# A fused transformer stack on one core: writing the shifted norm value in full on ScalarE, and forming its low part by a two-operand subtraction on VectorE

## The chip, the cores and the metric

The kernel runs on one core of one Trainium2 chip. The metric is the device time of one execution in microseconds, lower is better. The kernel before takes 3463.16 us in the median of three runs.

## The reference

The reference chains two small networks over 512 latent tokens and 256 context tokens of width 1024, all in float32. The first has two layers of attention and gated feed-forward parts; the second has a gated linear recurrence layer and a latent attention layer. What bears on this change is the modulated norm that stands ahead of every large projection:

```python
def rmsnorm(x, g):
    xf = x.astype(jnp.float32)
    y = xf * lax.rsqrt(jnp.mean(xf * xf, axis=-1, keepdims=True) + EPS)
    return (y * g.astype(jnp.float32)).astype(x.dtype)

def modulate(x, g, shift, scale):
    return rmsnorm(x, g) * (1 + scale) + shift
...
        a = modulate(h, norm1_g[l], sh1, sc1)
        ac = modulate(hc, norm1_g[l], csh1, csc1)
...
        h = h + g2 * swiglu(modulate(h, norm2_g[l], sh2, sc2), ffn_w_in[l], ffn_w_out[l])
```

Latent and context tokens have scales and shifts of their own. The output must agree with float32 arithmetic.

## The kernel before

**Layout.** Activations lie in SBUF with the 1024 features as eight chunks (`DC`) of 128 partitions and the tokens in the columns: 0 to 511 are the latent tokens (`LAT`), 512 to 767 the context tokens (`CTX`), `T` is 768. The residual `x` and the normed value `a` are tiles of 128 x 8 x 768. Each has a second name over the same memory, `x_r` and `a_r`, typed float32r, the type that TensorE multiplies in; what an engine writes through the second name is rounded to it.

**Products by high and low parts.** A float32 product is made of three float32r products (`split_product`, L670): high weight times high value, high weight times low value, low weight times high value. The value's high part is its rounded copy, the low part is the value minus that copy. For the normed value the high part lies in `x_r`, in place of the residual, which is spilled to DRAM beforehand where it is needed again; the low part lies in `a_r`, in place of the value itself. The weights are split by GpSimd (`split`, L569): a multiplication by one (L573) makes the high part and a subtraction (L576) the low part, in pieces of 256 columns in some stages and of 1024 in others.

**The norms.** `NORMS` (L301) lists nine; those of index 0, 1, 2, 3, 4, 5 and 7 are modulated and split (`SPLIT`, L307). Norms 0, 1, 2 and 7 cover 768 columns, done as one piece of 512 and one of 256 since the two kinds of tokens have different coefficients; norms 3 and 5 cover 512 columns, and norm 4 the 256 context columns. For each, statistics are gathered on TensorE, VectorE inverts them, ScalarE takes the root, and TensorE spreads it over the partitions of PSUM. Then the eight chunks go through three steps:

- VectorE, `norm` (L2343): L2382 multiplies `x` by the coefficient and the spread root into `a`, and adds one to the semaphore `scaled`.
- ScalarE, `shifted` (L1770): it waits for `scaled` and, in chunks 0 and 4 of a norm that spills, for the spill; L1779 adds the shift, a column of `mod`, and writes the high part to `x_r`; the semaphore is `a_high`.
- VectorE, `norm_low` (L2298): it waits for `a_high`; L2304 forms (a + shift) - high in one three-operand instruction into `a_r`; the semaphore is `a_ready`.

VectorE's order is written out by hand: scale chunk 0, scale chunk 1, low part of chunk 0, scale chunk 2, low part of chunk 1, and so on. TensorE waits for `a_ready` chunk by chunk in the first tiles of the stage that follows (`split_product`, L674).

**The stages that follow.** Norm 0 is followed by `even` (TensorE first does a group of modulation rows, then two tiles a chunk); norm 1 by the feed-forward `ffn_in(0)`, where TensorE does modulation rows (`ada_rows`, L777) before the first product and then two tiles of 768 columns a chunk; norm 2 by `odd` (three tiles a chunk, 512, 768 and 768 columns); norm 3 by `ffn_in(1)` (modulation rows, then two tiles of 512 columns a chunk). Norm 4 is done inside `ffn_in(1)`: after its turn 6 ScalarE writes eight high parts (L1826), and after turn 7 VectorE the eight low parts (L2514). Norm 5 is followed by `hgrn`: TensorE first does the context columns and then two tiles of 512 columns a chunk (`part`, L1431), with four small spreads behind chunk 1. ScalarE, `norm_bias` (L1783), copies that spread root away between chunks 3 and 4 and copies a weight tile (`hg_high`, L1794) between chunks 5 and 6. Norm 7 is followed by `mla`, four tiles a chunk (L1477). In norm 0 ScalarE writes level masks (L2269), copies a row (L1710) and then evacuates the first product (L1862).

Of the kernel before, what the change touches and what calls it, by code (L numbers as in the profile page):

```python
# [6 lines left out]
F32 = mybir.dt.float32  # L7
# [3 lines left out]
ALU = mybir.AluOpType  # L11
ACT = mybir.ActivationFunctionType
# [5 lines left out]
LAT, CTX = 512, 256  # L18
T = LAT + CTX
# [63 lines left out]
MOD = {}  # L83
# [7 lines left out]
def build(nc, streamA, streamB, streamC, x_in, ctx2_in, smalls_in, consts_in, lvl_in, sgu_in, out):  # L91
    with ExitStack() as ctx:
        def sb(name, shape, dt=F32):
            return ctx.enter_context(nc.sbuf_tensor(name, shape, dt))
# [3 lines left out]
        def sem(name):  # L98
            if name not in sems:
                sems[name] = ctx.enter_context(nc.semaphore(name))  # L100
            return sems[name]

        def both(name, shape):

            with nc.sbuf_tensor(name, shape, F32) as v:
                pass
            return v, sb(name + "_r", shape, F32R)
# [3 lines left out]
        x, x_r = both("x", [P, DC, T])  # L111
# [3 lines left out]
        a, a_r = both("a", [P, DC, T])  # L115
# [7 lines left out]
        mod = sb("mod", [P, 144, 2])  # L123
# [159 lines left out]
        def pieces(width):  # L283

            return [(0, LAT, 0)] + ([(LAT, CTX, 1)] if width == T else [])
# [10 lines left out]
        def halved(v):  # L296
# [4 lines left out]
        NORMS = [("norm1_g", 0, "sc1", "sh1", T), ("norm2_g", 0, "sc2", "sh2", T),  # L301
                 ("norm1_g", 1, "sc1", "sh1", T), ("norm2_g", 1, "sc2", "sh2", LAT),
                 ("norm_pre", 0, "sc", "sh", CTX), ("norm_pre", 0, "sc", "sh", LAT),
                 ("norm_post", 0, None, "gt", T),
                 ("norm_pre", 1, "sc", "sh", T), ("norm_post", 1, None, "gt", LAT)]
        MODULATED = [0, 1, 2, 3, 4, 5, 7]
        SPLIT = [0, 1, 2, 3, 4, 5, 7]  # L307
# [19 lines left out]
        def spans(n):  # L327

            return [(LAT, CTX, 1)] if n == 4 else pieces(NORMS[n][4])
# [1373 lines left out]
        def _(act):  # L1703
# [66 lines left out]
            def shifted(n, c):  # L1770

                m = MODULATED.index(n)
                shift = MOD[NORMS[n][3], NORMS[n][1]]
                if n in SPILL and c % 4 == 0:
                    act.wait_ge(x_out[c // 4], 16 * (SPILLS.index(n) + 1))
                act.wait_ge(sem("scaled"), DC * m + c + 1)
                for t0, tn, v in spans(n):
                    t = slice(t0, t0 + tn)
                    last = nc.scalar.activation((x_r if n in SPLIT else a)[:, c, t], a[:, c, t], ACT.Identity,  # L1779
                                                bias=mod[:, shift + c, v:v + 1])  # L1780
                last.then_inc(sem("a_high" if n in SPLIT else "a_ready"), 1)

            def norm_bias(n):  # L1783

                if n in MODULATED:
                    for c in range(DC):
                        shifted(n, c)
                        if n == 5 and c == 3:
                            act.wait_ge(sem("rstd_spread"), KEPT)
                            nc.scalar.activation(kept, ps[:, 5, :], ACT.Copy).then_inc(sem("rstd_ready"), 1)  # L1790
                        if n == 5 and c == 5:
                            hg_high(2)
# [12 lines left out]
            def ffn_in(l, width):  # L1805
                name = f"ffn_in{l}"

                def turn(g):
                    ada_copy(g + 12 * (l + 1), folded=g + 12 * (l + 1))
                    for j in range(2):  # L1810
                        act.wait_ge(readA, readA_after(name, g, 2 * j))
                        act.wait_ge(sem("ffn_up_free"), g * 2 + (24 * l + j + 1))
                        nc.scalar.activation(halved(sg[:, j, 0:width]), product_ps(4 * j, width), ACT.Silu) \
                            .then_inc(sem("ffn_gate_free"), 1)

                if l == 0:
                    with act.Fori(0, COUNT[name][0]) as g:
                        turn(g)
                else:
                    for g in range(COUNT[name][0]):  # L1820
                        turn(g)
                        if g == 3:
                            norm_root(4)
                        if g == 6:
                            for c in range(DC):
                                shifted(4, c)  # L1826
                act.wait_ge(readA, readA_after(name, COUNT[name][0] - 1, RA - 1))
                x_back(1 + 2 * l)
                ada_copy(12 * (l + 1) + COUNT[name][0], folded=12 * (l + 1) + COUNT[name][0])
# [465 lines left out]
        def _(dve):  # L2295
            TT, TS, STT = nc.vector.tensor_tensor, nc.vector.tensor_scalar, nc.vector.scalar_tensor_tensor

            def norm_low(n, c):  # L2298

                shift = MOD[NORMS[n][3], NORMS[n][1]]  # L2300
                dve.wait_ge(sem("a_high"), DC * SPLIT.index(n) + c + 1)
                for t0, tn, v in spans(n):
                    t = slice(t0, t0 + tn)
                    last = STT(a_r[:, c, t], a[:, c, t], mod[:, shift + c, v:v + 1], x_r[:, c, t].bitcast(F32),  # L2304
                               ALU.add, ALU.subtract)
                last.then_inc(sem("a_ready"), 1)

            def context_squares():

# [33 lines left out]
            def norm(n):  # L2343
# [34 lines left out]
                for c in range(DC):  # L2378
                    for t0, tn, v in pieces(width):
                        t = slice(t0, t0 + tn)  # L2380
                        if scale:
                            last = STT(a[:, c, t], x[:, c, t], coef[:, c, v:v + 1], rstd_ps(t), ALU.mult, ALU.mult)  # L2382
                        else:
                            STT(a[:, c, t], a[:, c, t], coef[:, c, v:v + 1], rstd_ps(t), ALU.mult, ALU.mult)
                    if scale:
                        last.then_inc(sem("scaled"), 1)
                    if n in SPLIT and c >= 1:
                        norm_low(n, c - 1)
                    if n in (6, 8) and c == 0:
                        dve.wait_ge(sem("x_back"), 16 * (6 if n == 6 else 7))  # L2390
                    if not scale:
                        add_back(c)
                if n in SPLIT:
                    norm_low(n, DC - 1)
# [90 lines left out]
            def ffn_in(l, width):  # L2485
# [15 lines left out]
                if l == 0:  # L2501
                    with dve.Fori(0, COUNT[name][0]) as g:
                        turn(g)
                else:
                    context_squares()
                    for g in range(COUNT[name][0]):
                        turn(g)
                        if g == 3:
                            context_inverse()
                        if g == 6:  # L2510
                            context_scaled()
                        if g == 7:
                            for c in range(DC):
                                norm_low(4, c)  # L2514
# [676 lines left out]
```

## Time and profile before

| what | value |
|---|---|
| median of 3 runs | 3463.16 us (3461.78 to 3463.73) |
| profiled execution, its span | 3462.0 us |
| TensorE (PE) busy | 3294.3 us, 95% |
| VectorE (DVE) busy | 1884.6 us, 54% |
| ScalarE (ACT) busy | 1162.7 us, 34% |
| GpSimd (POOL) busy | 1087.0 us, 31% |
| mean granted clock of TensorE | 0.974 |

The span is the time from the first to the last instruction of one profiled execution; the runs' times are those of whole executions, and no separate time was given for the profiled one. Busy times overlap between engines. In a timeline row stand the start and the duration in us, then engine, line, operation, the tiles written and read, their shapes and the number of instructions that were merged; in brackets the engine's idle time ahead of it and what ended that. Instructions of one engine overlap slightly, so the next one starts before the row's duration is over. A granted clock of 1.00 is 2.4 GHz, 0.50 is 1.2 GHz.

### The profile page before, as it was taken

What the parts mean: (1) busy time and instruction counts of PE and PEld (TensorE: products, weight loads), DVE (VectorE), ACT (ScalarE), POOL (GpSimd) and SP (SyncE); (2) the same over time, 40 slices, a digit from 0 to 9 for tenths busy, and PEclk for the clock granted to TensorE, in tenths of its full rate; (3) what the DMA queues carried; (4) which work ended last, traced back from release to release, by engine and by line L of the source; (5) the groups of instructions that cost most, each with busy time, mean ns of one, the idle gap of its engine ahead of it and who ended that gap; (6) DMA issues with size and microseconds to landing.
All of it is one profiled execution on the core that took longest, in us unless ns stands there. A gap on an engine that the chain in (4) does not pass through costs nothing.

```text
span 3462.0 us, 54094 instructions
## 1 busy us (share of the span) xinstructions
PE 3294.3 (95%) x21348; PEld 2904.8 (84%) x21348; DVE 1884.6 (54%) x2950; ACT 1162.7 (34%) x1886; POOL 1087.0 (31%) x832
## 2 busy tenths in 40 slices
PE   6998999999998988999999999999999998899998
PEld 5876899999996666777799999999999698788876
DVE  4545520001336665022848878787887765565667
ACT  3444221111213452101243434334343232455542
POOL 3331644545553216676910000000000061212225
PEclk8999999999999998999999999999999997999999
DMA  6222232324221014445321111111111221111112
GB/s 259 89 86 110 80 126 98 139 103 148 71 86 33 29 50 146 176 165 189 105 90 48 48 54 53 53 48 44 48 40 37 98 73 56 48 44 41 48 67 79
DMA packets 83010, 294.73 MB, mean 85 GB/s; under 512 B 8208, under 2 KB 10256, under 8 KB 81936
## 3 DMA queue, kind: packets, MB, share of 16 engines
q1 hardware_dynamic: 76096, 274.30, 22.9%
q10 hardware_dynamic: 6736, 17.83, 1.3%
q8 instruction: 139, 2.28, 0.3%
q14 instruction: 39, 0.32, 0.0%
HBM read 275.32 MB, written 16.78 MB: 84 GB/s over the span
## 4 chain that ended last, share of the span: by engine, by line
PE 68%; DVE 14%; issue 5%; DVEq 4%; POOL 4%; ACT 2%; POOLq 2%; DMA 1%; SPq 0%; ACTq 0%
PE ps L680 28%; PE ps L813 13%; PE ps L1494 4%; POOL ringA_r L576 2%; PE ps L1532 2%; DVE arena L2723 2%; DVEq L2714 2%; POOLq L574 2%; DVE arena L2713 2%; DVE rstd L2729 2%; DVE arena L2719 2%; PE ps L789 2%; DVE arena L2710 1%; PE ps L1143 1%; PE ps L1594 1%
## 5 line engine op out<-in xcount | busy, mean ns | idle before, releaser
L573 POOL TENSOR_TENSOR ringB_r<-ringA,consts 128x1024 fp32r<-128x1024 f32 (+1 forms) x270 | 399.6, 1491 | 1777.1 <-DVE arena L2798 1021.7
L680 PE MATMUL ps<-x_r,ringA_r 128*128 128x384 f32 (+1 forms) x2616 | 735.7, 350 | 3.3 <-DVE rstd L2729 2.4
L680 PE MATMUL ps<-x_r,ringB_r 128*128 128x384 f32 (+1 forms) x2616 | 724.7, 346 | 11.7 <-DVE a_r L2304 9.2
L680 PEld LDWEIGHTS ps<-x_r,ringB_r 128*128 128x128 f32 x2616 | 476.2, 189 | 40.4 <-issue 20.7
L576 POOL TENSOR_TENSOR ringA_r<-ringA,ringB_r 128x1024 fp32r<-128x1024 f32 (+1 forms) x270 | 500.2, 1864 | 27.6 <-issue 0.4
L680 PEld LDWEIGHTS ps<-x_r,ringA_r 128*128 128x128 f32 x2616 | 466.5, 189 | 30.9 <-DVE rstd L2729 6.0
L680 PE MATMUL ps<-a_r,ringA_r 128*128 128x384 f32 x1472 | 374.6, 335 | 0.0
L813 PE MATMUL ps<-a_r,ringB_r 128*128 128x384 f32 (+1 forms) x1376 | 341.5, 357 | 17.7 <-DVE a_r L2416 8.0
L2493 DVE TENSOR_TENSOR arena<-arena,ps 128x768 f32 (+1 forms) x44 | 36.1, 821 | 575.5 <-PE ps L680 366.6
L680 PE MATMUL ps<-a_r,ringB_r 128*128 128x384 f32 (+1 forms) x1144 | 344.0, 355 | 0.0
L813 PEld LDWEIGHTS ps<-a_r,ringB_r 128*128 128x128 f32 x1376 | 251.6, 191 | 38.8 <-DVE a_r L2416 13.9
L680 PEld LDWEIGHTS ps<-a_r,ringA_r 128*128 128x128 f32 x1472 | 266.3, 188 | 0.0
L2416 DVE TENSOR_TENSOR a_r<-arena,a_r 128x768 fp32r<-128x768 f32 (+1 forms) x120 | 163.7, 1402 | 187.3 <-ACT a_r L1853 187.2
L680 PEld LDWEIGHTS ps<-a_r,ringB_r 128*128 128x128 f32 x1144 | 211.2, 189 | 13.1
L813 PE MATMUL ps<-a_r,ringA_r 128*128 128x384 f32 (+1 forms) x688 | 206.2, 356 | 0.0
L1853 ACT ACTIVATE a_r<-arena 128x768 fp32r<-128x768 f32 (+1 forms) x120 | 83.4, 733 | 275.7 <-PE ps L813 268.4
L624 POOL TENSOR_TENSOR x_r<-ringA,consts 128x256 fp32r<-128x256 f32 x64 | 37.2, 613 | 344.1 <-DVE arena_r L2871 286.1
L1494 PE MATMUL ps<-arena_r 128*128 128x256 f32 (+1 forms) x768 | 141.8, 310 | 2.3 <-DVE arena_r L2857 1.5
L2416 DVE TENSOR_TENSOR arena_r<-arena,arena_r 128x768 fp32r<-128x768 f32 (+1 forms) x64 | 108.3, 1730 | 51.0 <-ACT arena_r L1853 50.7
L813 PEld LDWEIGHTS ps<-a_r,ringA_r 128*128 128x128 f32 x688 | 128.1, 191 | 8.9
L1494 PEld LDWEIGHTS ps<-arena_r 128*128 128x128 f32 x768 | 119.4, 188 | 12.7 <-issue 2.3
L2723 DVE TENSOR_TENSOR arena<-arena 128x768 f32<-128x768 f32 x112 | 107.5, 960 | 30.6 <-PE ps L1293 18.4
(382 smaller groups left out, 5653.2 us busy)
## 6 DMA issues: line engine op xcount, KB each, us to landing
ringA<-streamA SPq DMA_DIRECT2D x232, 512.0 KB, 3.5
arena<-streamC SPq DMA_DIRECT2D x136, 512.0 KB, 6.8
ringB<-streamB SPq DMA_DIRECT2D x100, 512.0 KB, 3.5
x_scratch<-x ACTq DMA_DIRECT2D x8, 1024.0 KB, 7.0
x<-x_in SPq DMA_DIRECT2D x2, 3072.0 KB, 12.2
x<-x_scratch SPq DMA_DIRECT2D x3, 2048.0 KB, 10.8
a<-streamC SPq DMA_DIRECT2D x8, 512.0 KB, 12.5
x_scratch<-x ACTq DMA_DIRECT2D x2, 1536.0 KB, 7.3
```

Of the source, the lines that this page charges most:

```text
L573: nc.gpsimd.tensor_tensor(high_r[:, high_slot, t], ring[:, slot, t], ones[:, 0:1].broadcast_to([P, n]), ALU.mult)
L574: pool.drain()
L576: last = nc.gpsimd.tensor_tensor(ring_r[:, slot, t], ring[:, slot, t], high_r[:, high_slot, t].bitcast(F32), ALU.subtract)
L680: mm = nc.tensor.matmul(ps[:, bank + half, 0:tn], wk, src[:, k, t], start=k == 0 and i == 0, stop=k == DC - 1 and i == 2)
L789: mm = nc.tensor.matmul(ps[32 * j:32 * j + 32, b, at:at + 256], spad[:, vec, 2 * t + k, :], ring[:, t, k, r * 256:(r + 1) * 256], start=t ...
L813: mm = nc.tensor.matmul(ps[:, 2 * n + half, 0:tn], w, src[:, t], start=k == 0 and i == 0, stop=k == nk - 1 and i == 2)
L1494: mm = nc.tensor.matmul(out, w, src, start=start and i == 0, stop=stop and i == 2, skip_group_check=True)
L1532: mm = nc.tensor.matmul(ps[:, 7, :], w, src[:, k, 0:LAT], start=k == 0 and i == 0, stop=k == DC - 1 and i == 2)
L1853: nc.scalar.activation(out_ring(name, p, chunk.shape[-1])[0], chunk, ACT.Copy).then_inc(sem("out_high"), 1)
L2416: TT(low, chunk, high.bitcast(F32), ALU.subtract).then_inc(sem("out_low"), 1)
L2713: TT(halves(H["ql"][:, p, :], h), halves(B["q"], h), P_queries, ALU.mult).then_inc(sem("hg_lvl"), 1)
L2723: TT(P_queries, P_queries, both_ways(P_, h, T - 1, h, True), ALU.mult)
```

## The change

After each norm ScalarE writes two results a piece: the high part to `x_r` as before, and the shifted value in full to `a`, in place. The second write carries the semaphore. VectorE's low part is then `a` minus the high part, one `tensor_tensor` over all columns of the norm, in place of one `scalar_tensor_tensor` a piece.

```diff
@@ shifted, ScalarE
                 act.wait_ge(sem("scaled"), DC * m + c + 1)
                 for t0, tn, v in spans(n):
                     t = slice(t0, t0 + tn)
-                    last = nc.scalar.activation((x_r if n in SPLIT else a)[:, c, t], a[:, c, t], ACT.Identity,
-                                                bias=mod[:, shift + c, v:v + 1])
-                last.then_inc(sem("a_high" if n in SPLIT else "a_ready"), 1)
+                    nc.scalar.activation(x_r[:, c, t], a[:, c, t], ACT.Identity, bias=mod[:, shift + c, v:v + 1])
+                    last = nc.scalar.activation(a[:, c, t], a[:, c, t], ACT.Identity, bias=mod[:, shift + c, v:v + 1])
+                last.then_inc(sem("a_high"), 1)
@@ norm_low, VectorE
-                shift = MOD[NORMS[n][3], NORMS[n][1]]
+                t = slice(LAT if n == 4 else 0, LAT if NORMS[n][4] == LAT else T)
                 dve.wait_ge(sem("a_high"), DC * SPLIT.index(n) + c + 1)
-                for t0, tn, v in spans(n):
-                    t = slice(t0, t0 + tn)
-                    last = STT(a_r[:, c, t], a[:, c, t], mod[:, shift + c, v:v + 1], x_r[:, c, t].bitcast(F32),
-                               ALU.add, ALU.subtract)
-                last.then_inc(sem("a_ready"), 1)
+                TT(a_r[:, c, t], a[:, c, t], x_r[:, c, t].bitcast(F32), ALU.subtract).then_inc(sem("a_ready"), 1)
```

## Rows read from the trace of the kernel before

**Rows 1.** The page: busy time of the engines, and the chain that ended last.

```profile
PE 3294.3 (95%) x21348; PEld 2904.8 (84%) x21348; DVE 1884.6 (54%) x2950; ACT 1162.7 (34%) x1886; POOL 1087.0 (31%) x832
...
PE 68%; DVE 14%; issue 5%; DVEq 4%; POOL 4%; ACT 2%; POOLq 2%; DMA 1%; SPq 0%; ACTq 0%
```

**Rows 2.** Groups by line and shape: busy us, mean ns, idle before.

```profile
L2304 DVE SCALAR_TENSOR_TENSOR a_r<-a,mod,x_r 128x512 fp32r<-128x512 f32 x48 | 38.2, 797 | 2.9 <-ACT x_r L1779 2.0
...
L2304 DVE SCALAR_TENSOR_TENSOR a_r<-a,mod,x_r 128x256 fp32r<-128x256 f32 x40 | 28.7, 732 | 0.1
```

**Rows 3.** Timeline of norm 1: ScalarE, VectorE, and TensorE's first and seventh pair.

```profile
443.94 2.13 ACT L1779 ACTIVATE x_r<-a,mod 128x512 fp32r<-128x512 f32 x4 [2.94 <-DVE a L2382]
...
445.10 1.15 DVE L2304 SCALAR_TENSOR_TENSOR a_r<-a,mod,x_r 128x512 fp32r<-128x512 f32 x2 [0.20 <-ACT x_r L1779]
...
446.39 0.95 PE L680 MATMUL ps<-x_r,ringB_r 128*128 128x384 f32 x2 [0.23 <-DVE a_r L2304]
...
448.92 0.51 PE L680 MATMUL ps<-x_r,ringB_r 128*128 128x384 f32 x2
```

**Rows 4.** Timeline of VectorE: two adds of f32 tensors in SBUF.

```profile
1031.46 0.96 DVE L2483 TENSOR_TENSOR rstd<-rstd,sq 128x768 f32<-128x768 f32 x1
...
1337.63 0.69 DVE L2483 TENSOR_TENSOR rstd<-rstd,sq 128x512 f32<-128x512 f32 x1
```

**Rows 5.** Timeline of TensorE: the first product behind norm 7.

```profile
2911.37 0.77 PE L680 MATMUL ps<-x_r,ringB_r 128*128 128x512 f32 x1 [3.80 <-DVE a_r L2304]
```

**Rows 6.** Timeline of norm 2: VectorE, GpSimd, TensorE.

```profile
1040.94 1.82 DVE L2304 SCALAR_TENSOR_TENSOR a_r<-a,mod,x_r 128x512 fp32r<-128x512 f32 x2 [0.20 <-ACT x_r L1779]
...
1041.31 1.17 POOL L576 TENSOR_TENSOR ringA_r<-ringA,ringB_r 128x256 fp32r<-128x256 f32 x1
...
1042.91 0.77 PE L680 MATMUL ps<-x_r,ringB_r 128*128 128x512 f32 x1 [4.47 <-DVE a_r L2304]
```

**Rows 7.** Timeline of norm 3: ScalarE, GpSimd, TensorE, VectorE, TensorE.

```profile
1346.59 1.33 ACT L1779 ACTIVATE x_r<-a,mod 128x512 fp32r<-128x512 f32 x2 [2.26 <-DVE a L2382]
...
1347.77 2.65 POOL L576 TENSOR_TENSOR ringA_r<-ringA,ringB_r 128x1024 fp32r<-128x1024 f32 x1
...
1348.69 0.50 PE L680 MATMUL ps<-x_r,ringB_r 128*128 128x512 f32 x1
...
1348.76 2.22 DVE L2304 SCALAR_TENSOR_TENSOR a_r<-a,mod,x_r 128x512 fp32r<-128x512 f32 x1
...
1351.04 0.50 PE L680 MATMUL ps<-x_r,ringB_r 128*128 128x512 f32 x1 [0.69 <-DVE a_r L2304]
```

**Rows 8.** Timeline of norm 5: ScalarE (chunks 0, 4), TensorE (chunks 0, 2).

```profile
1764.13 1.34 ACT L1779 ACTIVATE x_r<-a,mod 128x512 fp32r<-128x512 f32 x2 [1.96 <-DVE a L2382]
...
1770.49 1.33 ACT L1779 ACTIVATE x_r<-a,mod 128x512 fp32r<-128x512 f32 x2
1771.72 1.04 ACT L1798 ACTIVATE ringA_r<-ringB 128x1024 fp32r<-128x1024 f32 x1
...
1766.61 0.40 PE L1437 MATMUL ps<-x_r,ringA_r 128*128 128x512 f32 x1
...
1769.72 0.48 PE L1437 MATMUL ps<-x_r,ringA_r 128*128 128x512 f32 x1
```

**Rows 9.** Timeline: TensorE and ScalarE by norm 0, ScalarE behind norm 4.

```profile
52.30 3.64 PE L789 MATMUL ps<-arena,spad 128*32 128x256 f32 x32 [7.02 <-DMA arena<-streamC]
...
72.80 0.81 ACT L1862 ACTIVATE ringA<-ps 128x768 f32<-128x768 f32 x1 [2.26 <-PE ps L680]
...
1535.11 0.38 ACT L1710 ACTIVATE arena<-ps 128x256 f32<-128x256 f32 x1 [6.82 <-PE ps L789]
```

**Rows 10.** Stretches: busy us of PE, PEld, DVE, ACT, POOL; PEclk, DMA, GB/s.

```profile
447.00:448.00 1.00, 1.00 (x7) 1.00 (x6) 1.00 (x3) 0.67 (x2) 0.00 (x0) 0.91 0.00 0
1047.00:1048.00 1.00, 1.00 (x5) 1.00 (x4) 1.00 (x3) 0.07 (x1) 0.00 (x0) 0.54 0.00 0
2915.00:2916.00 1.00, 1.00 (x7) 1.00 (x7) 1.00 (x3) 0.54 (x2) 0.00 (x0) 0.99 0.00 0
```

## The prediction

> **What bounds the kernel now.** I read the page first [rows 1]: TensorE is busy 95% of the span and its lines are most of the 68% that it has of the chain that ended last; VectorE and ScalarE are busy for 54% and 34%. So time saved on VectorE or spent on ScalarE matters only where TensorE waits for it. Then the instruction groups of the lines that the diff touches [rows 2]: the low write (L2304) stands there with 48 instructions of 512 columns and 40 of 256, and the high write (L1779) has as many, one for each. That is norms 0, 1, 2, 3, 5 and 7 with eight chunks of 512, and norms 0, 1, 2, 7 and 4 with eight of 256. Their averages mix disturbed and undisturbed instructions, so I took each norm's timeline, one engine at a time.
>
> The pattern is plainest in norm 1 [rows 3]. VectorE waits for ScalarE's first chunk; its low writes start at 445.10 and take 1.15 us, and TensorE starts 0.14 us after their end, at 446.39. From there it is never short of a chunk: chunk 1 starts at 448.92, and a chunk is 12 matmuls of 384 columns. Two of them go every 0.347 us once the clock is up, 2.08 us a chunk, and VectorE delivers one in 2.11 us, from a lead of half a us. So a norm costs what its first low part costs, and after that only what an engine takes over a chunk beyond TensorE.
>
> **The change part by part.**
>
> ScalarE, chunks of 768 columns. Four high writes, two chunks, take 2.13 us [rows 3], of which 0.09 is the last one's overlap with its follower: 1.02 us a chunk, 0.62 after a write of 512 and 0.40 after one of 256. The change doubles the writes: 2.04 us a chunk, 88 instructions and 48 x 0.62 + 40 x 0.40 = 46 us of ScalarE in all. VectorE's signal follows the last of four, so the first chunk's comes 1.02 us later (0.62 for 512 columns).
>
> VectorE, chunks of 768. Two three-operand writes (1.15 us) become one subtraction. The nearest instructions, adds of two f32 tensors in SBUF, took 0.96 us for 768 columns and 0.69 for 512 [rows 4]. The changed line itself isn't in the trace; its bounds are 0.96 and the old 1.15, and I take the add, 0.19 us less to the end.
>
> A page speaks for a larger gain: the Trainium skill, "Vector Engine (DVE) Microarchitecture Reference", section "Points that are easy to get wrong", says that this three-operand form with two SBUF sources that are not bf16 runs at half throughput. The pair of 1.15 us against the add's 0.96 doesn't bear that out; by that rule the pair would take near twice the add.
>
> Now each norm.
>
> Norm 1: the first low part is ready 1.02 - 0.19 = **0.83 us** later. TensorE waited 0.23 us already, so nothing covers it. Afterwards ScalarE sets the pace at 2.04 us a chunk where TensorE needs 2.08, so the delay doesn't grow, by a margin of 0.04.
>
> Norm 7 [rows 5]: TensorE waited 3.80 us, again for a chunk of 768: **0.83 us**. It has four products a chunk there, so only the start counts.
>
> Norm 2 [rows 6]: GpSimd is splitting weights in pieces of 256 columns, and its pieces and the low writes hold each other up: the pair took 1.82 us instead of 1.15, two waits of 0.33 on average, and one GpSimd piece 1.17 us. One instruction waits once: 0.96 + 0.33 = 1.29, so 1.02 + 1.29 - 1.82 = **0.5 us**; 0.2 with no wait, 0.9 with a wait twice as long.
>
> Norm 3 [rows 7], 512-column chunks. TensorE was covered: it worked on modulation rows until 1348.69, and the first low part was ready. GpSimd's subtraction began at 1347.77; chunk 1's low write, started at 1348.76, took 2.22 us and came out 0.56 us after GpSimd's end (1350.42). TensorE lost 0.69 us and took chunk 1 at 1351.04. After the change chunk 0's signal comes at 1346.59 + 2 x 0.62 + 0.14 = 1347.97, now 0.2 us behind GpSimd's start. So chunk 0 is the one that is caught: out at about 1350.7 (GpSimd's piece may be 0.3 shorter, as no low write delays it), TensorE at 1350.8, and 6 matmuls of 512 at 0.228 later, at 1352.2, it takes chunk 1 instead of at 1351.04: **1.2 us**. It is 0 if VectorE gets in first, 1.5 if GpSimd's piece stays as long.
>
> The Trainium skill, "SBUF — State Buffer", section "Who interferes with whom", says that VectorE with two SBUF inputs and GpSimd share a read interface as an exclusive lock, and that who issues second waits for the whole instruction. The 2.22 us agree with that.
>
> Norm 5 [rows 8]: TensorE has context products until 1766.61; the first low part would be ready at 1764.13 + 1.24 + 0.14 + 0.69 + 0.14 = 1766.34, still covered. TensorE takes 1.37 us a chunk and ScalarE 1.24, but ScalarE also loads a weight tile (1.04 us, 0.97 to the next start) between chunks 5 and 6. From 1770.49, chunk 4's start: chunk 5 is written at 1772.97, the tile at 1773.94, chunk 6 at 1775.18, and TensorE has it at 1775.18 + 0.14 + 0.69 + 0.14 = 1776.15. Now it takes it at 1769.72 + 4 x 1.37 = 1775.2. **0.9 us**; 0.3 if the steps overlap better.
>
> Norms 0 and 4 cost nothing, with these covers [rows 9]. In norm 0 TensorE waits for a modulation DMA until 52.30 and then works 3.64 us on it, when its first low parts have long been there; ScalarE's later work shifts by 1.0 us, and its next evacuation waited 2.26 us. Without that cover the excess would count. In norm 4 the extra writes are 8 x 0.40 = 3.2 us, and ScalarE stood idle 6.82 us behind them. Behind norms 1, 2, 3 and 7 too it next waits for TensorE, so nothing queued behind the extra writes is late. No DMA is moved; the spill waits stand ahead of the same chunks.
>
> Sum: 0.83 + 0.83 + 0.5 + 1.2 + 0.9 = **4.3 us**. The profiled span is 3462.0 us, so 3466.3; the median of the runs is 1.2 above it, so 3467.5. That is 0.12%, inside the 0.2% (6.9 us) that a measurement of this kernel can tell from no change.
>
> **TensorE's clock** is what the sum leaves out. It was at its 1.2 GHz level when norms 1, 2 and 7 started their products, and rose to 2.4 GHz at 447.2, 1047.9 and 2915.0 (from the means of 0.91, 0.54 and 0.99 [rows 10]): 0.8, 5.0 and 3.6 us after the starts [rows 3, 5, 6]. At half speed 3.6 us cost 1.8. A later start can shorten such a stretch or lengthen it; I take no change, and 1.8 us a norm as the bound either way.
>
> **Rivals.**
>
> *Forecast*, chance 0.55: the first-chunk delays, 3467.5.
>
> *Slower by the clock*, 0.12: the gaps ahead of the products grow by about 0.8 us in norms 1, 2 and 7, one of 2 us opens in norm 3, and the clock rises later. Price 1.8 us for each such start; with three it is 4.3 + 5.4 = 9.7, so 3472.9, and it decides from two on (4.3 + 3.6 = 7.9). For it: norm 1's clock rises so early only because of the work ahead, and norm 3 has no gap now. Against: in norms 2 and 7 it is low already.
>
> *ScalarE sets the pace*, 0.05: if the in-place write costs 0.1 us more than the high write, 768 columns take 2.24 us against TensorE's 2.08, over seven chunks 1.1 us in norm 1 and about as much in norms 3 and 5: 3470.8. At 0.2 us it is over 3474. For it: no in-place write of L1779 is in the trace. Against: only the destination differs.
>
> *Covered*, 0.17: norm 3's low part gets in ahead of GpSimd (-1.2), norm 5 overlaps (-0.6), and low-clock stretches end sooner (-1 to -2): 3463.7 to 3464.7.
>
> *VectorE's gain decides*, 0.06: if the new subtraction came out at half the add, 0.48 us, norms 1 and 7 would start 0.35 us later each instead of 0.83: 3466.5. No row gives a reason.
>
> *Faster by over 0.2%*, 0.05: several low-clock stretches shortened at once, here and in later stages. No stall that the change removes is worth it.
>
> Same: 0.55 + 0.17 + 0.06 = 0.78; slower 0.12 + 0.05 = 0.17; faster 0.05. The range runs from 3462.0 (covered, with one stretch of 1.8 gained) to 3472.0 (the forecast with two stretches lost and norms 2 and 3 at their upper bounds).
>
> **What would show it.** L1779's two successors with 176 instructions in place of 88, at 0.72 and 0.49 us; one subtraction of 0.96 in place of the pairs; VectorE's wait for ScalarE ahead of norm 1's first low write at 1.2 us in place of 0.20; TensorE's wait in norm 1 at 1.06 in place of 0.23, in norm 7 at 4.6 in place of 3.80, and a gap of 2 us in norm 3. I am wrong if TensorE waits for chunks 1 to 7 of norm 1, if norm 3 starts with no gap, or if the difference lies outside the norms.

## The result, and the profile after

The changed kernel took 3470.64 us in the median of 7 runs (3468.45 to 3472.56), the kernel before 3461.78 (3458.51 to 3463.94): a ratio of 1.0026, 95% interval 1.0015 to 1.0036, or 9 us (5 to 12). That is 3 us above the forecast and inside its range. It is also just past the 0.2% that the forecast called no change, though the interval reaches below it.

The page of the changed kernel; the groups behind it come from the view by line and shape.

```profile
PE 3294.7 (95%) x21348; PEld 2905.8 (84%) x21348; DVE 1882.1 (54%) x2918; ACT 1206.4 (35%) x1974; POOL 1089.1 (31%) x832
...
PE 72%; DVE 14%; DVEq 4%; issue 3%; ACT 3%; POOL 2%; DMA 1%; POOLq 1%; SPq 0%; ACTq 0%
```

```profile
L2302 DVE TENSOR_TENSOR a_r<-a,x_r 128x768 fp32r<-128x768 f32 x32 | 32.4, 1014 | 11.5 <-ACT a L1780 11.2
L2302 DVE TENSOR_TENSOR a_r<-a,x_r 128x512 fp32r<-128x512 f32 x16 | 12.9, 807 | 5.5 <-ACT a L1780 5.1
...
L1779 ACT ACTIVATE x_r<-a,mod 128x512 fp32r<-128x512 f32 x48 | 34.4, 717 | 20.4 <-DVE a L2378 19.7
L1780 ACT ACTIVATE a<-a,mod 128x512 f32<-128x512 f32 x48 | 34.0, 708 | 0.0
```

ScalarE has its 88 more instructions and is busy 43.7 us longer [rows 1]; the kept copy costs what the high part costs (708 ns against 717). VectorE has 32 fewer and saves 2.5 us. Its wait for ScalarE is the price: 11.2 and 5.1 us, where all low writes of 512 columns together waited 2.0 [rows 2].

Norm 1, in the timeline of the changed kernel:

```profile
444.10 0.72 ACT L1779 ACTIVATE x_r<-a,mod 128x512 fp32r<-128x512 f32 x1 [2.95 <-DVE a L2378]
...
446.26 0.96 DVE L2302 TENSOR_TENSOR a_r<-a,x_r 128x768 fp32r<-128x768 f32 x1 [1.21 <-ACT a L1780]
...
447.37 0.58 PE L680 MATMUL ps<-x_r,ringB_r 128*128 128x384 f32 x2 [1.61 <-DVE a_r L2302]
```

From ScalarE's first write to TensorE's first product it is 447.37 - 444.10 = 3.27 us; it was 446.39 - 443.94 = 2.45 [rows 3]. So the step costs 0.82. TensorE's gap grew by more (0.23 to 1.61), since its clock was already up when it did the work ahead of it (3.09 us for what took 3.64), and that was over sooner.

Norm 2, norm 7:

```profile
1042.33 0.96 DVE L2302 TENSOR_TENSOR a_r<-a,x_r 128x768 fp32r<-128x768 f32 x1 [1.21 <-ACT a L1780]
...
1043.44 0.77 PE L680 MATMUL ps<-x_r,ringB_r 128*128 128x512 f32 x1 [4.62 <-DVE a_r L2302]
...
2914.00 0.76 PE L680 MATMUL ps<-x_r,ringB_r 128*128 128x512 f32 x1 [4.62 <-DVE a_r L2302]
```

In norm 2 the subtraction came behind GpSimd's last piece and took its undisturbed 0.96; the gap grew by 0.15 [rows 6]. In norm 7 it grew by 0.82 [rows 5].

The clock in the same trace, by stretches (columns as in [rows 10]):

```profile
1049.00:1050.00 1.00, 1.00 (x6) 0.82 (x6) 1.00 (x2) 1.00 (x3) 0.00 (x0) 0.89 0.00 0
1353.10:1356.20 3.10, 3.10 (x8) 2.38 (x8) 2.96 (x5) 2.88 (x6) 0.00 (x0) 0.50 0.00 0
1357.00:1360.00 3.00, 3.00 (x15) 2.45 (x14) 2.85 (x5) 2.81 (x6) 0.00 (x0) 1.00 0.00 0
2919.00:2920.00 1.00, 1.00 (x5) 1.00 (x4) 0.98 (x2) 0.89 (x3) 0.00 (x0) 0.63 0.00 0
```

The 0.89 puts norm 2's rise at 1049.2 (half speed for 0.22 of that us), 5.8 us behind its first product, where it was 5.0. The 0.63 puts norm 7's at 2919.7, 5.7 us behind, where it was 3.6. And norm 3 has a stretch at 1.2 GHz where none was: 8 products in 3.1 us, then 15 in 3.0.

Norm 3, timeline of GpSimd, VectorE and TensorE:

```profile
1348.87 2.36 POOL L576 TENSOR_TENSOR ringA_r<-ringA,ringB_r 128x1024 fp32r<-128x1024 f32 x1
...
1349.19 2.58 DVE L2302 TENSOR_TENSOR a_r<-a,x_r 128x512 fp32r<-128x512 f32 x1 [0.80 <-ACT a L1780]
...
1351.92 0.47 PE L680 MATMUL ps<-x_r,ringB_r 128*128 128x512 f32 x1 [1.87 <-DVE a_r L2302]
```

It is the forecast's picture: chunk 0 is caught behind GpSimd (0.69 undisturbed, 2.58 here) and TensorE loses 1.87 us.

Norm 5, ScalarE's tile and the subtraction of chunk 6:

```profile
1775.42 1.05 ACT L1798 ACTIVATE ringA_r<-ringB 128x1024 fp32r<-128x1024 f32 x1
...
1777.72 0.69 DVE L2302 TENSOR_TENSOR a_r<-a,x_r 128x512 fp32r<-128x512 f32 x1 [0.79 <-ACT a L1780]
```

The subtraction of chunk 6 waits for ScalarE, which did the tile in between. TensorE takes chunk 6 at 1778.46, 9.38 us behind its first product of 512 columns (1769.08), where it was 8.65 (1766.61 to 1775.26); with chunk 7 the delay is 0.87 us.

**Where it went, stretch by stretch.** TensorE executes the same list of matmuls in all these kernels, so the start of the n-th one can be set beside that of the n-th in the trace of before. Below is by how much a stretch is longer than there, in us: around norms 1 (437 to 473 us in the kernel before), 2 (1031 to 1070), 3 (1337 to 1400), 5 (1755 to 1790) and 7 (2850 to 2985). The experiments are named as in the next section. "Excess" is the mean of a kernel's runs above the mean of the kernel before, measured beside it, with its standard error (two samples).

| kernel | n1 | n2 | n3 | n5 | n7 | excess of the mean |
|---|---|---|---|---|---|---|
| after | 0.2 | 1.7 | -0.8 | 3.8 | 1.1 | 8.4 ± 0.9 |
| e1 again | 0.3 | 1.7 | -0.7 | 0.9 | 3.4 | 8.8 ± 1.1 |
| e3 VectorE's half | -0.4 | -0.4 | -3.0 | 2.9 | -1.7 | -1.6 ± 0.8 |
| e5 ScalarE's half | 1.9 | 1.8 | 3.9 | 0.9 | 1.0 | 10.5 ± 0.9 |
| e6 chunk 0 alone | 2.0 | 1.7 | -0.9 | 0.0 | -1.6 | 6.5 ± 1.2 |
| e4 all but chunk 0 | -0.2 | 0.0 | 3.6 | 0.9 | 0.4 | 6.3 ± 0.8 |
| e12 the same again | -0.6 | 0.2 | 3.7 | 0.9 | 0.5 | 5.7 ± 0.9 |
| e7 norms 0, 1, 2, 4, 7 | 0.3 | 1.7 | -1.7 | 0.0 | -1.7 | 2.7 ± 0.7 |
| e8 norms 3, 5 | -0.8 | -0.1 | -0.9 | 0.9 | 0.6 | 4.1 ± 1.2 |
| e9 all but norm 3's chunk 0 | 0.3 | 1.7 | 2.1 | 0.9 | 3.4 | 9.1 ± 0.9 |
| e10 norm 3's chunk 0 alone | -0.6 | 0.1 | -0.9 | 3.0 | -2.1 | 3.1 ± 0.9 |
| e11 norm 5 alone | -0.6 | 0.1 | -3.2 | 0.9 | -2.1 | 1.3 ± 1.0 |
| e13 before, squares late | -0.1 | 0.0 | -3.8 | 0.0 | -0.1 | -3.3 ± 0.8 |

Single traces differ by some us from stretches at 1.2 GHz that fall now here, now there (the 2.9 to 3.8 in column n5 are a stretch ahead of norm 5, in kernels with and without the change in it). What holds over many traces: n2 is +1.7 wherever its chunk 0 is new and at most 0.2 elsewhere, n5 +0.9 wherever norm 5 is new, and n3 has levels (about -3, -2 to -1, 0 and 2 to 4) that the last experiments explain.

### The profile page after: what moved, and what is told of

Same layout as the page of the kernel before. It is cut to its first block, busy times and chain, and to the rows that moved or that the text cites. A ratio compares the mean times of both kernels' runs of the same rounds, so it can differ in the third digit from the quotient of the medians.

```text
span 3466.3 us, 54150 instructions
## 1 busy us (share of the span) xinstructions
PE 3294.7 (95%) x21348; PEld 2905.8 (84%) x21348; DVE 1882.1 (54%) x2918; ACT 1206.4 (35%) x1974; POOL 1089.1 (31%) x832
## 4 chain that ended last, share of the span: by engine, by line
PE 72%; DVE 14%; DVEq 4%; issue 3%; ACT 3%; POOL 2%; DMA 1%; POOLq 1%; SPq 0%; ACTq 0%
PE ps L680 33%; PE ps L813 13%; PE ps L1494 4%; PE ps L1532 2%; DVE arena L2719 2%; DVEq L2710 2%; PE ps L789 2%; DVE arena L2709 2%; DVE rstd L2725 2%; DVE arena L2715 1%; DVE arena L2706 1%; PE ps L1143 1%; PE ps L1594 1%; PE ps L1414 1%; PE ps L1293 1%
## 5 line engine op out<-in xcount | busy, mean ns | idle before, releaser
L576 POOL TENSOR_TENSOR ringA_r<-ringA,ringB_r 128x1024 fp32r<-128x1024 f32 (+1 forms) x270 | 496.5, 1851 | 27.6 <-issue 0.4
```

Source lines behind the costliest of these rows:

```text
L576: last = nc.gpsimd.tensor_tensor(ring_r[:, slot, t], ring[:, slot, t], high_r[:, high_slot, t].bitcast(F32), ALU.subtract)
```

## The experiments

**e1**: the changed kernel once more, unaltered, for more runs of it.

> The change, unaltered. The theory: the change costs 4.3 us by the later first low part of norms 1, 2, 3, 5 and 7 (0.8, 0.5, 2 to 3, 0.5 to 0.9 and 0.8 us in the traces), and the rest of the measured 9 us is low-clock stretches of TensorE that fall elsewhere from run to run. Then the median lies 4 to 9 us above the kernel before, and a new trace shows the same starts of TensorE behind the norms within 0.1 us of each other, but other low-clock stretches. The rival that the whole 9 us is fixed: 8 to 10 us again, and the low-clock stretch ahead of norm 5 (1759 us) stands in this trace too.

3470.54 us (3463.21 to 3475.42, 11 runs), before 3460.40 (27 runs); ratio 1.0022, interval 1.0013 to 1.0031. Two sets of runs (8.4 ± 0.9 and 8.8 ± 1.1 in the means) now put the cost at about 9 us, twice the sum's 4.3. The first figure of the expectation and its rival both allow that, but the stretch at 1.2 GHz ahead of norm 5 is not in this trace, so it is no fixed part of the cost.

**e3**: VectorE's half alone. ScalarE writes as before; VectorE subtracts with two operands over all columns, and the shift is left out of the low part.

```diff
-                shift = MOD[NORMS[n][3], NORMS[n][1]]
+                t = slice(LAT if n == 4 else 0, LAT if NORMS[n][4] == LAT else T)
                 dve.wait_ge(sem("a_high"), DC * SPLIT.index(n) + c + 1)
-                for t0, tn, v in spans(n):
...
-                last.then_inc(sem("a_ready"), 1)
+                TT(a_r[:, c, t], a[:, c, t], x_r[:, c, t].bitcast(F32), ALU.subtract).then_inc(sem("a_ready"), 1)
```

> The kernel before with VectorE's half of the change alone: one subtraction of a and the high part over all columns, while ScalarE writes the high part alone. It leaves the shift out of the low part. By the theory: first products behind norms 1 and 7 are 0.19 us earlier than before, norm 2 up to 0.5, no gap in norm 3; time 0 to 2 us below before, which a measurement can hardly tell. If VectorE's rate were a bound of the norms (rival): over 3 us below before.

3459.60 us (11 runs); ratio 0.9997, interval 0.9988 to 1.0006. The gap ahead of norm 7 was 3.61, 0.19 less than before: VectorE's gain at that start is 1.15 - 0.96, no more. (Ahead of norm 2 the gap is 3.61 too, 0.86 less, where GpSimd no longer holds up the low part.)

**e5**: ScalarE's half alone. It also writes the kept copy in place; VectorE keeps the three-operand form, which now adds the shift a second time.

```diff
-                    last = nc.scalar.activation((x_r if n in SPLIT else a)[:, c, t], a[:, c, t], ACT.Identity,
-                                                bias=mod[:, shift + c, v:v + 1])
+                    nc.scalar.activation(x_r[:, c, t], a[:, c, t], ACT.Identity, bias=mod[:, shift + c, v:v + 1])
+                    last = nc.scalar.activation(a[:, c, t], a[:, c, t], ACT.Identity, bias=mod[:, shift + c, v:v + 1])
```

> ScalarE's half of the change alone: it writes the high part and, in place, the shifted value; VectorE keeps the three-operand form, which adds the shift to the low part a second time (a wrong low part, the same work). If ScalarE's doubled writes carry the cost: TensorE's first product behind norms 1 and 7 about 1.0 us later than before, a gap of 2 us in norm 3, norm 5's chunk 6 late by 0.7 to 1; mean time 8 to 11 us above before, at or above the change. If the subtraction has a part in the cost (rival): below the change by 2 us or more.

3471.74 us (9 runs), before 3461.07 (33 runs); ratio 1.0028, interval 1.0018 to 1.0037. The gap ahead of norm 7 is 4.81, 1.01 over that of before. The halves add up in the means: -1.6 + 10.5 = 8.9, the excess of the whole. ScalarE's second writes are the cost. But the gap of 2 us expected in norm 3 didn't come: GpSimd had waited 0.51 us for a DMA, so its subtraction began at 1352.32, and VectorE's first low part, at 1352.10, got in ahead of it. The gap ahead of the first product was 0.12, and chunk 1 was the one caught, for 1.10. So norm 3 is a race, and in it the halves don't add up trace by trace (3.9 and -3.0 against -0.8 for the whole). ScalarE's load by itself wasn't measured: a kernel for it, e2, which writes the high part twice and keeps no copy, gave no time.

**e4** and **e6** split the chunks: e4 is the change with chunk 0 of every norm as before, e6 the change for chunk 0 alone (its condition is c != 0). The diff is against the changed kernel.

```diff
+                    if c == 0:
+                        last = nc.scalar.activation(x_r[:, c, t], a[:, c, t], ACT.Identity, bias=mod[:, shift + c, v:v + 1])
+                        continue
...
+                if c == 0:
...
+                    for t0, tn, v in spans(n):
+                        last = STT(a_r[:, c, t], a[:, c, t], mod[:, shift + c, v:v + 1], x_r[:, c, t].bitcast(F32),
+                                   ALU.add, ALU.subtract)
```

> The change, but chunk 0 of every norm goes the old way (one high write a piece, three-operand low part). By the theory of the first chunk: TensorE starts behind norms 1, 2 and 7 as in the kernel before within 0.1 us, no gap in norm 3 ahead of its first product, norm 5 still 0.5 to 0.9 us late at chunk 6; time 0.5 to 3 us above before. If ScalarE's pace over all chunks is the cost (rival): 4 to 9 us above before, as the change.

> The change for chunk 0 of every norm alone, chunks 1 to 7 the old way: the complement of the kernel whose chunk 0 was old, which stayed 6 us above before where the change is at 8 to 9. If the parts add up, the first chunks cost 2 to 3 us in time. If, by the theory, first chunks bring the late start and with it a longer low-clock stretch in norm 7 and a new one in norm 3: 4 to 6 us. Starts of TensorE behind norms 1 and 7 at 0.8 us later, the gap in norm 3 there, norm 5's chunk 6 in time.

e4: 3467.67 us (11 runs); ratio 1.0018, interval 1.0009 to 1.0027. e6: 3467.40 us (12 runs); ratio 1.0019, interval 1.0010 to 1.0027. Chunk 0 alone costs 6.5 us, but without it 6.3 remain, where I had expected 0.5 to 3. Together that is 12.8 for a change that costs 8.8. So the theory of the first chunks was at best half of it, or taking chunk 0 out had brought something of its own.

**e7** and **e8** split the norms, with the same two edits under another condition: e7 has the change in norms 0, 1, 2, 4 and 7, e8 in norms 3 and 5 (the old way where NORMS[n][4] != LAT).

```diff
+                    if n in (3, 5):
```

> The change in norms 0, 1, 2, 4 and 7 alone, norms 3 and 5 the old way. Sum of the prediction for these: 0.83 + 0.5 + 0.83 = 2.2 us, plus 1 to 2 us if norm 7's late start lengthens its low-clock stretch as in the two traces of the change. Rival, a cost outside the norms that any added ScalarE work brings: 5 us or more.

> The change in norms 3 and 5 alone, the complement of the run before. Sum of the prediction: 1.2 + 0.9 = 2.1 us; with the low-clock stretch that follows norm 3's gap (1353 to 1356 us in both traces of the change) 3.5 to 4.5. Norms 1, 2 and 7 start as before. Together with the wide norms it should give the change's 8 to 9 us.

e7: 3463.58 us (11 runs); ratio 1.0007, interval 0.9998 to 1.0016. e8: 3464.21 us (11 runs); ratio 1.0011, interval 1.0002 to 1.0020. The sum gave 2.2 for e7's norms and 2.1 for e8's; the means say 2.7 and 4.1. Together that is 6.8 ± 1.4, for the 8 to 9 expected. With norm 3's gap of 1.9 us a stretch at 1.2 GHz of 3.4 us followed each time (after, e1, e6, e8), 0.6 to 1.5 us behind the first product, and it never stood there without the gap.

**e9, e10, e11, e12** belong together: e9 takes norm 3's chunk 0 out of the change, e10 has that chunk alone, e11 has norm 5 alone, and e12 repeats e4. The condition below is e9's; e10 has (n, c) != (3, 0), e11 n != 5.

```diff
+                    if (n, c) == (3, 0):
```

> The change everywhere but in chunk 0 of norm 3, which is done as before (ScalarE writes only the high part, VectorE adds the shift and subtracts). If norm 3's gap of some 2 us and the stretch at 1.2 GHz behind it carry a fixed part of the excess, this run has no gap ahead of norm 3's first product, no such stretch right behind it, and its mean is some 3.5 us below the full change's (+8.9 above the kernel before, so about +5.4). If the excess comes from late starts of any kind or from the halves' load, it stays at +8 to +9, whatever the trace shows at norm 3.

> The change for chunk 0 of norm 3 alone, every other chunk as before. Gap and clock theory: the gap of 1.9 to 2.1 us and a stretch of 3.4 us at 1.2 GHz (cost 1.7 us) right behind it, mean +3.5 us above the kernel before (range 2.5 to 4.5). If the stretch only moves low-clock time that falls elsewhere anyway, +1 to +2.

> The change in norm 5 alone. The sum of the prediction gives +0.9 (0.75 at chunk 6, the rest at the context's). As norms 3 and 5 together gave a mean of +4.1, this gives +0.5 to +1 if norm 3 carries the rest, and more than 2 if norm 5 sheds clock of its own.

> The same kernel as the one with chunk 0 of each norm as before, again, on whichever chip this is. Its first runs gave +6.3 us in the mean (median ratio 1.0018) where the traces of the starts give under 1.5. If the first figure was the placement of low-clock stretches on that chip, this gives +1 to +3; if the remaining chunks carry a real cost, it gives +5 to +7 again.

e9: 3471.10 us (11 runs), before 3461.52 (35 runs); ratio 1.0027, interval 1.0018 to 1.0036. e10: 3464.60; 1.0010, 1.0001 to 1.0018. e11: 3463.49; 1.0004, 0.9995 to 1.0013. e12: 3467.45 (12 runs); 1.0015, 1.0007 to 1.0024.

e11 is the forecast's term. e10 is near what gap and clock give together (3.1 for 3.5). e12 shows that e4's 6.3 was no accident. And e9 falls: the gap and the stretch behind it were gone, as expected, and no time came back (9.1 where 5.4 was expected). Its trace shows why. This is 27 us behind norm 3's start, in e9, TensorE and then VectorE:

```profile
1371.47 0.39 PE L680 MATMUL ps<-x_r,ringA_r 128*128 128x512 f32 x1
1375.95 0.77 PE L680 MATMUL ps<-x_r,ringB_r 128*128 128x512 f32 x1 [4.09 <-issue]
```

```profile
1363.36 0.43 DVE L2325 TENSOR_TENSOR sq<-x 128x256 f32<-128x256 f32 x1
1363.86 1.96 DVE L2327 TENSOR_TENSOR rstd<-rstd,sq 128x256 f32<-128x256 f32 x1
1365.90 2.46 DVE L2325 TENSOR_TENSOR sq<-x 128x256 f32<-128x256 f32 x1
1368.43 1.96 DVE L2327 TENSOR_TENSOR rstd<-rstd,sq 128x256 f32<-128x256 f32 x1
1370.46 2.44 DVE L2325 TENSOR_TENSOR sq<-x 128x256 f32<-128x256 f32 x1
1372.98 1.99 DVE L2327 TENSOR_TENSOR rstd<-rstd,sq 128x256 f32<-128x256 f32 x1
1375.13 0.69 DVE L2501 TENSOR_TENSOR arena<-arena,ps 128x512 f32<-128x512 f32 x1 [0.16 <-issue]
```

TensorE starts 0.13 us behind the end of VectorE's eviction (1375.13 + 0.69 = 1375.82): it waits for the bank of PSUM that this eviction empties, although the view names only "issue". The eviction stands in VectorE's program behind the context's squares and sums, which follow norm 3's last low part. One takes 0.43 us, and the next starts 0.5 behind it; from 1363.54 on GpSimd splits weights, and each that is left takes 1.96 to 2.46. In e9 five are left. The kernel before has the same, with four left:

```profile
1368.68 1.96 DVE L2317 TENSOR_TENSOR sq<-x 128x256 f32<-128x256 f32 x1
1370.71 2.45 DVE L2319 TENSOR_TENSOR rstd<-rstd,sq 128x256 f32<-128x256 f32 x1
1373.32 0.69 DVE L2493 TENSOR_TENSOR arena<-arena,ps 128x512 f32<-128x512 f32 x1 [0.16 <-issue]
```

```profile
1374.14 0.47 PE L680 MATMUL ps<-x_r,ringB_r 128*128 128x512 f32 x1 [1.91 <-issue]
```

The Trainium skill ("SBUF — State Buffer", "Who interferes with whom") has this as an exclusive lock between VectorE with two SBUF inputs and GpSimd; the squares at GpSimd's own pace (1.89 to 2.40 us an instruction) agree with it, as the forecast's 2.22 us did.

In all traces (e13 is the next experiment) TensorE's second gap in norm 3 goes by one count, the squares and sums that run beside GpSimd ahead of the first eviction:

| left over | second gap, us | kernels |
|---|---|---|
| 0 | none | e6, e10, e13 |
| 2 | 0 to 0.7 | after, e1, e8, e3 |
| 3 | 0.4 | e11 |
| 4 | 1.9, 2.0 | before, e7 |
| 5 | 4.1 to 4.6 | e9, e4, e12, e5 |

Only the gaps at four and five are the eviction's. Those at two and three (0.24, 0.70, 0.40) end by the view with a weight piece of GpSimd (L576), 1.5 us and more behind the eviction's end.

The count is set by two times. The squares start when VectorE is through with norm 3, and the new form ends it later, as ScalarE's second writes set its pace: the first square into `sq` starts 11.0 us and more behind the first product in e9, e4 and e12, for 10.3 in the kernel before. GpSimd starts 15.1 to 16.0 us behind the first product, whatever the form. With the caught chunk 0 the first product itself is late, and VectorE, which does not wait for TensorE, is about 1.1 us further by then (that square at 10.0 in the changed kernel). So the first gap buys off the second, and the change as a whole had both effects in norm 3. In the old norm 3 it is a close race: the instruction that decides between three and four starts 0.08 and 0.05 us behind GpSimd in the kernel before and in e7, but 0.01 ahead of it in e11.

Two means don't fit this well. In e10 the first gap comes and the second goes, so by its trace norm 3 is 0.9 us shorter than in the trace of before; its mean of 3.1 ± 0.9 is near the expected 3.5, but the reasoning behind 3.5 left the second gap out. And e9's norm 3 is 2.9 us longer than the changed kernel's in the traces, while its mean is only 0.3 to 0.7 above, with an error of 1.3. That one gap buys off the other is read from single traces, then, and no mean shows it.

**e13** tests that on the kernel before, where nothing else is changed: the last three of the context's seven pairs go behind the first turn of the feed-forward.

```diff
-                for c in range(1, DC):
+                for c in range(1, 5):
...
+            def context_squares_late():
+                t = slice(LAT, T)
+                for c in range(5, DC):
...
                         turn(g)
+                        if g == 0:
+                            context_squares_late()
```

> The kernel before, all norms as before, but of the context's seven pairs of square and sum (VectorE, between norm 3's last low part and the first eviction of the feed-forward) the last three stand behind the first turn. The traces show a second gap of TensorE in norm 3, 24.6 to 28.1 us behind its first product: 1.91 us in the kernel before, 0.24 in the full change, 4.1 to 4.6 in the three kernels with chunk 0 old and the rest new. My theory: it is VectorE's eviction that ends it, held by the squares that run beside GpSimd (2.0 to 2.5 us each in place of 0.43); four of them in the kernel before, five or six in the others, two in the full change. Then this run shows no gap above 0.3 us there and no low-clock stretch behind it, and its mean is 1.5 to 3.5 us below the kernel before. If the gap is something else's (the issue that the profile names), it stays at 0.4 to 2 us, the squares behind the first turn cost nothing, and the mean is within 1 us.

3459.11 us (3456.54 to 3461.08, 11 runs), before 3461.05 (15 runs); ratio 0.9990, interval 0.9981 to 0.9999; in the means 3458.6 against 3461.9. The timeline of VectorE in e13:

```profile
1363.42 0.69 DVE L2503 TENSOR_TENSOR arena<-arena,ps 128x512 f32<-128x512 f32 x1
1372.61 0.69 DVE L2503 TENSOR_TENSOR arena<-arena,ps 128x512 f32<-128x512 f32 x1 [8.51 <-PE ps L680]
...
1373.56 2.11 DVE L2327 TENSOR_TENSOR sq<-x 128x256 f32<-128x256 f32 x1 [0.18 <-issue]
```

Where the kernel before waited to 1374.14, TensorE works on, and the stretch at 1.2 GHz that stood behind that wait is gone too. By stretches (us, TensorE busy with its count, PEclk, DMA, GB/s), first the kernel before and then e13:

```profile
1372.00:1374.00 2.00, 0.22 (x1) 1.00 0.27 47
1375.70:1379.00 3.30, 3.30 (x10) 0.50 0.00 0
```

```profile
1372.00:1376.00 4.00, 4.00 (x19) 1.00 0.46 160
1376.00:1380.00 4.00, 4.00 (x20) 1.00 0.00 0
```

Norm 3's stretch is 3.8 us shorter, gap and clock (1.9 + 1.7), and every other column of the table is within 0.1. The moved squares took up to 2.46 us each and hid behind TensorE. The mean and the trace agree with the theory, and the rival (within 1 us, a gap left) is out; the kernel is faster than the one before and the changed one, if by little.

## Why the prediction was right in its range and too low in its sum

- **Norms 1 and 7, 0.83 each.** Right: 0.82 from ScalarE's first write to the first product, 0.82 more gap in norm 7. ScalarE then didn't set norm 1's pace. Over the stretch norm 1 cost 0.2 to 0.3 against the trace of before (whose clock rose late in it), and 0.8 to 1.1 against e8, e10 and e11, where norm 1 is old too. In e5 and e6, with gaps of 1.89 and 2.02 us there, a stretch at 1.2 GHz came on top, and norm 1 cost 1.9 and 2.0 in all.
- **Norm 2, 0.5.** The start came out at the lower bound, 0.15 (no wait at GpSimd). The stretch cost 1.7 all the same, in all six traces in which ScalarE's chunk 0 is new: here the failing step is "**I take no change**" for the clock. The stretch at 1.2 GHz that ends in norm 2 is 17.1 us long in all six, and 13.7 in all eight traces with the old one. The clock rose 5.8 us behind the first product in the changed kernel, 5.2 to 5.8 in e1, e5, e6, e7 and e9, and 3.0 to 5.0 in those with ScalarE's chunk 0 as before (5.35 in e3).
- **Norm 3, 1.2.** The collision was right in place and size (a gap of 1.87, for 2). Its follow-up was not worked out: behind it stands a stretch at 1.2 GHz, 3.4 us long and so worth 1.7, which the forecast had only as a rival. And the step stopped at chunk 1: the eviction behind the context's squares, a gap of 1.91 us in the trace that I had, wasn't read, so neither was what a later or earlier end of norm 3 does to it. The net is -0.8 against the trace of before. Its stretch at 1375.7 isn't always there, though, and neither is that gap: against the mean of the four traces in which ScalarE does norm 3 as before and the squares are in place (0, -3.0, -1.7, -3.2) it is +1.2. In e7 a second gap of 2.03 us had no such stretch behind it. That this is the forecast's figure is luck: it is the sum of terms of which the forecast had only the first gap.
- **Norm 5, 0.9.** Right: 0.87 to 0.94 in every trace with the new form there and no stretch ahead of it, 0.74 of it at chunk 6, the forecast's place; e11 measured 1.3 ± 1.0.
- **Norms 0 and 4, nothing.** No stretch by them is longer in a way that goes with the change.
- **The rival "slower by the clock"** (0.12) was half true. It wanted the rise later in norms 1, 2 and 7 and a gap in norm 3, at 1.8 us for each. It came in norm 2, in norm 3, and in norm 7 of after, e1 and e9 (5.7 to 6.1 us behind the first product, for 3.6) but not of e5 (3.5), e6 and e7 (2.8); not in norm 1. The column of norm 7 spreads widely: -2.1 to 0.6 with the old chunk 0, and -1.7, -1.6, 1.0, 1.1, 3.4, 3.4 with the new.
- **VectorE's gain decides, ScalarE sets the pace, covered**: none of them. The kept copy costs the same as the high part, and VectorE's half alone is worth -1.6 ± 0.8.

**The sum again**, for the changed kernel: the five stretches come to 6.0 us in its trace and to 5.5 in e1's, where the forecast had 4.3. But about 2.9 of the 6.0 are the stretch ahead of norm 5, which e1 lacks and which e3 and e10 have without the change there; 3.1 are left. And one trace is one execution: that of before took about 3463.8 us (its span and 1.80 outside it), 2 above that kernel's mean of 3461.8, and that of the changed kernel took 3468.45, 1.7 below its mean of 3470.2. So their spans are 4.3 us apart where the means are 8.4 apart. The rest up to 9 is not placed firmly. Some 0.35 us lie outside the span (below). The old norm 3 was mostly cheaper than in the one trace of before, 2 us in the mean of four. What else there is sits in stretches that the change doesn't touch, at 1.2 GHz in one trace and not in the next, and single traces can't tell whether their mean moved. The forecast named a difference outside the norms as a sign of being wrong; how much of the 9 us lies there, the runs leave open. Open too is whether norm 7's later rise is bound to the change. So the range held because it left room for two lost stretches; the step that was too small is the clock, at nothing in the sum.

## What to carry to other kernels

When a step delays a first chunk, follow every engine that runs on without waiting to the next place where the engine that sets the time needs it; a later end of one norm met a queue of small VectorE instructions that GpSimd stretches fivefold, and counted in steps of 2 us. When two gaps can trade places, taking one away tells nothing until the trace shows that the other stayed. And price each new gap of TensorE with the clock behind it: here 1.9 us of waiting mostly cost 3.6 in the trace. Last, where a cost is a few tenths of a percent, set several traces of the old kernel beside the new one's: one trace of each was 4 us off the difference of the means.

## What the runs showed of the hardware that was not expected

- A wait for a bank that VectorE had still to empty stands in the profile as "issue" (1.91, 4.09 us). The start 0.13 us behind the eviction's end, in both kernels, gave it away.
- TensorE went down to 1.2 GHz within 1.5 us behind norm 3's gap of only 1.9 to 2.1 us, for 3.4 us, in all five traces with that gap (after, e1, e6, e8, e10), and likewise behind norm 1's gaps of 1.89 and 2.02 (e5, e6), but not behind those of 0.65 to 1.74, nor behind e7's second gap in norm 3 of 2.03.
- The time outside the span is 1.80 us in the kernel before, 1.79 to 1.82 in e5, e6, e10, e11 and e13, but 2.07 to 2.17 in after, e1, e3, e4, e7 and e9, in the mean of each one's runs. e8 and e12 lie between (1.88, 1.95). It goes neither with ScalarE's half nor with VectorE's, and stays unexplained.
